# Hybrid decoder block on 8 cores: the residual written into PSUM ahead of the output projection

## The diff under test

The residual `x_own` is loaded into `tok` ahead of the weights of output unit 0 instead of unit 6. ScalarE copies it into BZ once the recurrence gate has been read from there (`rgate_step`). All matmuls of the output projection accumulate into BZ with `start=False`; the read-out of the heads writes BX. The two additions on VectorE are gone, and the squares, the gain of the first half and the last multiplication read PSUM.

```diff
-    + own("rg", 5, 6, 7) + [("rgout",), ("state", 1, 3), ("V", 1, 4, 0, 4), ...
+    + own("rg", 5, 6, 7) + [("rgout",), ("xres",), ("state", 1, 3), ("V", 1, 4, 0, 4), ...
-        OWN, GATE = BX, BZ
+        OWN, GATE, OUTB = BX, BZ, BZ
-        O_BATCH = [BZ[:, 0:HALF], BZ[:, HALF:2 * HALF]]
+        O_BATCH = [BX[:, 0:HALF], BX[:, HALF:2 * HALF]]
# sync
-                if unit == OUT[6]:
+                if unit == OUT[0]:
                     sp.wait_ge(tok_turned, 6)
                     sp.dma_start(tok[:], x_own).then_inc(xres_loaded, 16)
# scalar
+            def place_residual():
+                act.wait_ge(xres_loaded, 16)
+                act.wait_ge(rgate_step, 1)
+                act.activation(OUTB[:], tok[:], ACT.Copy).then_inc(xres_placed, 1)
             def square(h):
-                act.wait_ge(res_ready, h + 1)
-                act.activation(FS[1][:, cols], res[:, cols], ACT.Square, accum_out=fss[:, h:h + 1]).then_inc(fss_ready, 1)
+                act.wait_ge(unit_done, len(UNITS) - 2 * (1 - h))
+                act.activation(FS[1][:, cols], OUTB[:, cols], ACT.Square, accum_out=fss[:, h:h + 1]).then_inc(fss_ready, 1)
# vector
-            def residual(h):
-                cols = slice(h * HALF, (h + 1) * HALF)
-                dve.wait_ge(unit_done, len(UNITS) - 2 * (1 - h))
-                dve.wait_ge(xres_loaded, 16)
-                dve.tensor_tensor(res[:, cols], OWN[:, cols], tok[:, cols], ALU.add).then_inc(res_ready, 1)
-                elif kind == "res":
-                    residual(0)
             dve.wait_ge(gain_loaded, 48)
             dve.wait_ge(y_turned, 2)
-            dve.wait_ge(res_ready, 1)
-            dve.tensor_tensor(og[:, 0:HALF], res[:, 0:HALF], gain[:, 0:HALF], ALU.mult).then_inc(fgain_ready, 1)
             dve.wait_ge(fss_ready, 1)
+            dve.tensor_tensor(og[:, 0:HALF], OUTB[:, 0:HALF], gain[:, 0:HALF], ALU.mult).then_inc(fgain_ready, 1)
             dve.tensor_scalar(fsum[:], fss[:, 0:1], 1.0 / D, EPS, ALU.mult, ALU.add).then_inc(fsum_ready, 1)
-            residual(1)
             dve.wait_ge(frms_ready, 1)
             dve.reciprocal(frin[:], frms[:]).then_inc(frin_ready, 1)
             dve.wait_ge(frin_ready, 1)
-            dve.wait_ge(res_ready, 2)
-            dve.scalar_tensor_tensor(out=res[:, HALF:D], in0=res[:, HALF:D], scalar=frin[:, 0:1], in1=gain[:, HALF:D],
+            dve.scalar_tensor_tensor(out=res[:, HALF:D], in0=OUTB[:, HALF:D], scalar=frin[:, 0:1], in1=gain[:, HALF:D],
# tensor, output units
-                        pe.wait_ge(yp_ready, 1)
+                        pe.wait_ge(xres_placed, 1)
                         pe.wait_ge(tok_lo, 4)
-                            mm = pe.matmul(OWN[:, cols], a[:, 2 * pair + e, :], w[:, slot, e * HALF:(e + 1) * HALF],
-                                           start=(not branch and pair == 0 and e == 0 and i == 0),
+                            mm = pe.matmul(OUTB[:, cols], a[:, 2 * pair + e, :], w[:, slot, e * HALF:(e + 1) * HALF], start=False,
# tensor, read-out
-                pe.wait_ge(rgate_step, 1)
+                pe.wait_ge(yp_ready, 1)
```

More of the change, by code:

```diff
@@ L63 @@
     + own("rg", 2, 3, 4) + [("state", 1, 2), ("tok", 5), ("V", 1, 3, 0, 4), ("level", 3), ("V", 1, 3, 4, 8), ("level", 4)]
-    + own("rg", 5, 6, 7) + [("rgout",), ("state", 1, 3), ("V", 1, 4, 0, 4), ("level", 5), ("V", 1, 4, 4, 8)]
+    + own("rg", 5, 6, 7) + [("rgout",), ("xres",), ("state", 1, 3), ("V", 1, 4, 0, 4), ("level", 5), ("V", 1, 4, 4, 8)]
     + out(0, 1, 2) + [("state", 1, 4), ("level", 6), ("V", 1, 5, 0, 4), ("level", 7), ("V", 1, 5, 4, 8)]
@@ L206, in build_program @@
         gain_loaded = sem("gain_loaded")
-        xres_loaded = sem("xres_loaded")
+        xres_loaded, xres_placed = sem("xres_loaded"), sem("xres_placed")
         out_stored = [sem(f"out_stored{h}") for h in range(2)]
@@ L228, in build_program @@
         y_turned, yhi_ready, ylo_ready = sem("y_turned"), sem("yhi_ready"), sem("ylo_ready")
-        res_ready, fss_ready, fgain_ready = sem("res_ready"), sem("fss_ready"), sem("fgain_ready")
+        fss_ready, fgain_ready = sem("fss_ready"), sem("fgain_ready")
         fin_ready = [sem(f"fin_ready{h}") for h in range(2)]
@@ L520, in _ @@
                     y_turn(args[0])
+                elif kind == "xres":
+                    place_residual()
                 elif kind == "res":
```

## What the kernel has to compute

```python
h = rmsnorm(x, norm1_g)
proj = einsum('btd,de->bte', h, w_in)                 # 1024 -> 6 * 1024
y_pool = causal_multiscale_pool(pool_in, pool_w, pool_scale) * silu(pool_gate)
rec = hgrn2_chunked(silu(q), 1 - f, i_in, log(f))     # gated linear recurrence, 8 heads of 128
y_rec = per_head_rmsnorm(rec) * rec_norm_g * silu(rec_gate)
y = concatenate([y_pool, y_rec], axis=-1)             # 2048 channels
x = x + einsum('bte,ed->btd', y, w_out)               # 2048 -> 1024
return rmsnorm(x, final_norm_g)
```

## Baseline

| | |
|---|---|
| time | 313.28 us |
| profiled execution | 312.64 us; span of its slowest core (core 3) 310.9 us, cores 307.1 to 310.9 us |
| PE busy | 297.5 us (96%) |
| DVE busy | 207.2 us (67%) |
| ACT busy | 133.7 us (43%) |
| mean granted TensorE clock, core 3 | 0.985 |
| loads of weight units | 63 issues of 512 KB, 4.1 us from issue to landing (median) |

### Profiler output for the unedited kernel

One profiled execution on the slowest core, in us unless ns is written; L12 is line 12 of the kernel. 1 busy time (PEld: TensorE's weight loads), 2 busy tenths in 40 slices (PEclk: granted clock), 3 DMA queues, 4 the chain that ended last, 5 costly groups with the idle time before them and its releaser, 6 DMA issues. The chain is left out here.

```text
span 310.9 us, 3877 instructions; the slowest of 8 cores (307.1 to 310.9 us)
## 1 busy us (share of the span) xinstructions
PE 297.5 (96%) x1544; PEld 253.2 (81%) x1544; DVE 207.2 (67%) x216; ACT 133.7 (43%) x159; POOL 31.9 (10%) x18
## 2 busy tenths in 40 slices
PE   6999999999999879999999999999999999999991
PEld 5788888888888759888888888888888889888871
DVE  1599729968798896475564568596385846524584
ACT  3997456121524343453474422344040531404563
POOL 0000000000399591000100000000000000000000
PEclk9799999999999997999999999999999999999998
DMA  6993580322034324544664621351533416351141
GB/s 154 303 316 116 202 264 5 90 113 71 0 134 140 133 70 148 190 135 145 203 196 134 203 67 67 100 176 67 201 76 131 145 57 236 121 185 70 54 149 67
DMA packets 12977, 42.23 MB, mean 136 GB/s; under 512 B 1568, under 2 KB 2848, under 8 KB 12960
## 3 DMA queue, kind: packets, MB, share of 16 engines
q1 hardware_dynamic: 12816, 41.98, 41.4%
q10 hardware_dynamic: 144, 0.01, 0.0%
HBM read 41.46 MB, written 0.52 MB: 135 GB/s over the span
## 5 line engine op out<-in xcount | busy, mean ns | idle before, releaser
L554 DVE TENSOR_TENSOR w_lo<-w_raw,w_hi 128x1024 fp32r<-128x1024 f32 x55 | 81.4, 1494 | 45.5 <-ACT w_hi L381 44.3
L381 ACT ACTIVATE w_hi<-w_raw 128x1024 fp32r<-128x1024 f32 x55 | 57.9, 1058 | 43.3 <-DMA w_raw<-w_units 9.1
L863 PE MATMUL BW<-v_hi,h_hi 128*128 128x512 f32 x128 | 51.9, 406 | 0.0
L863 PE MATMUL BW<-v_lo,h_hi 128*128 128x512 f32 x128 | 50.0, 391 | 0.0
L863 PE MATMUL BW<-v_hi,h_lo 128*128 128x512 f32 x128 | 49.9, 390 | 0.0
L435 ACT ACTIVATE v_pre<-BW,rin 128x512 f32<-128x512 f32 x14 | 9.6, 688 | 47.5 <-PE BW L863 47.4
L863 PEld LDWEIGHTS BW<-v_lo,h_hi 128*128 128x128 f32 x128 | 24.0, 188 | 5.3
L863 PEld LDWEIGHTS BW<-v_hi,h_lo 128*128 128x128 f32 x128 | 24.1, 189 | 4.3
L863 PEld LDWEIGHTS BW<-v_hi,h_hi 128*128 128x128 f32 x128 | 24.1, 188 | 4.2
L416 ACT ACTIVATE FS<-FS 128x1024 f32<-128x1024 f32 x8 | 8.5, 1061 | 20.3 <-DVE FS L603 20.2
L613 DVE TENSOR_TENSOR_SCAN FS<-FS,zero 128x896 f32<-128x896 f32 x8 | 16.2, 2019 | 0.3
(11 more groups left out here) (188 smaller groups left out, 555.5 us busy)
## 6 DMA issues: line engine op xcount, KB each, us to landing
w_raw<-w_units SPq DMA_DIRECT2D x63, 512.0 KB, 4.1
w_raw<-w_first SPq DMA_DIRECT2D x8, 192.0 KB, 9.8
rinB<-gains SPq DMA_DIRECT2D x3, 512.0 KB, 5.1
kT<-x_t SPq DMA_DIRECT2D x2, 512.0 KB, 7.8
kT<-x_t SPq DMA_DIRECT2D x2, 256.0 KB, 5.5
v_own<-x_t SPq DMA_DIRECT2D x1, 512.0 KB, 9.7
S<-x_t SPq DMA_DIRECT2D x1, 512.0 KB, 10.4
Q<-x_t SPq DMA_DIRECT2D x1, 512.0 KB, 11.2
```

Of the source, the lines that this page charges most:

```text
L381: act.activation(split_target(unit, w_hi, v_hi), raw(n), ACT.Copy).then_inc(hi_ready, 1)
L554: dve.tensor_tensor(split_target(unit, w_lo, v_lo), raw(n), split_target(unit, w_hi, v_hi).bitcast(f32), ALU.subtract).then_inc(lo_ready, 1)
L863: mm = pe.matmul(BW[:, t % 2 * HALF:(t % 2 + 1) * HALF], x[:, k, tile], w[:, cols], start=(k == 0 and i == 0), stop=(k == KT - 1 and i == ...
```

## Measured

The kernel needs nearly the same time, 0.34% less.

The median goes from 313.44 us to 312.40 us (20 runs each); the ratio is 0.9966 with a 95% interval of 0.9953 to 0.9980, about 1.07 us less, clear of zero. Medians are over all executions; ratios leave out those in which the cores of one die ran at a lower clock.

A forecast was written before the change was run, and what follows sets the result against it. The prediction took the kernel's end to be bound by a chain behind the second residual addition, not TensorE's speed. Addition with handover 0.72 plus VectorE's lateness 0.38 gave 313.28 - 1.10 = 312.2 us, range 311.6 to 313.0.

The forecast's parts named there:

- VectorE's lateness: Kernel's end: VectorE, busy with the first half's gain and sum, adds the second half's residual late; removing this saves 0.38 us.
- The addition is worth 0.72 us: Kernel's end: taking out the second half's residual addition, with its handover to ScalarE's square, saves 0.72 us.
- The reason given for that lateness: Kernel's end: VectorE had just multiplied the first half by the gain, 0.69 us, and formed its sum.
- TensorE's end stays where it was: Output projection: the last product ends at 304.51 us as before, so the second square can start at 304.54 instead of 305.64.
- The copy, the early load and the swapped banks cost nothing: Before the output projection: copy ends about 248.6, 3.3 us to spare; residual's load opens at 230.31, some 17 us early.
- The adverse way that I named: First output units: the residual's load makes their weights late, TensorE passes on 2.0 us, kernel takes 314.2; slower has chance 0.07.
- Reading PSUM in the last multiplication costs nothing: Last multiplication: reading PSUM instead of SBUF adds nothing, as the addition reading PSUM took 0.69 us for as many columns.

## Looking back

### Why the prediction was right, and which step was not

The main cause: the addition of the residual's second half, with its handover to ScalarE, no longer stands between TensorE's last product and the final norm, and VectorE's lateness ahead of it is gone too. Before, the first store was issued 3.26 us after the last product (mean of eight cores), after the change 2.03 us. With zeros copied into PSUM in place of the residual and both additions put back at the end, the time was that of before again (ratio 1.0003, 0.9981 to 1.0026). The whole kernel went from 313.44 to 312.40 us, ratio 0.9966 (0.9953 to 0.9980).

1. **The addition is worth 0.72 us: right.** With the last weights' load left out of both kernels, so that VectorE was on time, the first store came 2.85 us behind TensorE's last product with the additions and 2.09 without them, the same on all cores within 0.01: 0.76 us.

2. **VectorE's lateness is worth 0.38 us: right for the core that it was read from.** From the last product to the store the change took 3.26 - 2.03 = 1.23 us in the mean; less 0.76 this leaves 0.47 for the lateness, 0.36 on the core that I read, 0.18 on the core with the earliest last weights and 0.65 on those with the latest. That my one core lay near the mean was luck. Measured from the last read-out product, where TensorE's own end counts too, the end became 1.15 us shorter, which leaves 0.39. A part could be had without the change: with the second addition only moved ahead of the first half's gain and sum, the store came 2.99 us behind the last product on every core. The end was 0.31 us shorter than before, but the last weights of that execution were earlier too; the order's own share is an estimated 0.14.

3. **The reason given for that lateness was only its last link.** I put it down to the gain and the sum of the first half, which stood just ahead of the addition. They belong to it, as the order just told shows. But they had slack to give: without the load of the last weights, and with the same order, VectorE was through with them 0.18 us before TensorE's last product ended, and the addition came 0.04 us after it. The chain began with the last weights. Their low-part split on VectorE stood ahead of the first addition; first square, gain, sum and second addition followed in fixed steps. So in the kernel before the store came 6.53 to 6.54 us after the start of the last high-part split on all eight cores. The one core that I read had 0.41 us from the last product's end (304.51) to the second addition (304.92) and the store 3.16 us behind the product; on the cores with the latest weights the store came 3.44 us behind it, and on one of them VectorE began the addition 0.68 us after the product. The Trainium skill, page "PSUM — Partial Sum Buffer", section "Engine vs sequencer instructions", calls the queues of ScalarE and VectorE strictly first in, first out. The timelines agree: in the kernel before, the first half was complete on TensorE at 301.80 us on core 3, and its addition came only at 303.37, behind the split begun at 302.22.

4. **TensorE's end stays where it was: nearly right.** I took the 304.54 us of the old trace for the new kernel. In the mean the last product moved by 0.07 us (10.75 to 10.82 us behind the last read-out product), but on the slowest profiled core by 0.73 (10.67 to 11.40), where the last weights took 4.30 us to land against 3.31 before and TensorE waited for their low part. So on that core the end became only 0.39 us shorter (13.83 to 13.44). Whether the change has a part in this stays open: from the freeing of the raw buffer to the last split it took 3.57 and 3.40 us in the means of the two executions with the old middle of the kernel, and 3.71 and 3.73 in the two with the new one, but single cores ran from 3.19 to 3.93 and from 3.25 to 4.40, and one execution of each kernel can't part an effect of 0.2 us from chance. The change took VectorE out of the way behind the last weights, not the weights; on cores where they are late they now set the end through TensorE, 5.13 us ahead of the store.

5. **The copy, the early load and the swapped banks cost nothing: right as far as the runs can tell.** The copy ended 3.28 us before the first output unit (3.3 foreseen). With the additions put back behind all of this, the time was 313.34 us, ratio 1.0003 (0.9981 to 1.0026), and the fixed 6.54 us behind the last split returned. The adverse way that I named, late weights of the first output units, did not come about: from the last turned piece, behind which the residual's load is issued, to the first output unit it is 22.2 us, and from there to the last read-out product 41.9, on every core of both kernels.

6. **Reading PSUM in the last multiplication costs nothing: right.** It took 0.75 us from SBUF and 0.75 from PSUM.

One thing on the accumulation onto ScalarE's data. The Trainium skill, page "PSUM — Partial Sum Buffer", section "The four PSUM rules", says that a write by ScalarE does not touch the marks by which a product without the start flag adds or overwrites; it adds where an earlier product has left the mark set. Here the gate's products have written both halves of BZ before, so by that rule they add, and no extra product is needed to make them. No run here shows the marks themselves. The flag has no price that the trace shows: the first two products of the output projection took 0.61 us with it (on the first of them) in the kernel before and 0.62 us without it after.

### What to carry to other kernels

Ahead of a final norm, work that can be put in front of the last accumulation (a residual, a bias) leaves the chain behind it by its full length and handover, here 0.76 us for 512 columns, if a bank is free early and an engine idles there. Read what sets the tail from several cores: an event from which the end keeps the same distance on all of them lies on its chain, and here that was the split of the last weights, not the last product. It is a link and not yet the cause: after the change the store keeps 2.03 us from the last product on every core, and on some the late weights still set when that product ends. Taking the suspected wait away settles it, as leaving out the last load did here. On an engine that works in order, a late split delays everything behind it, so move or remove what stands between it and the last step.

### What was unexpected in the hardware

- A wait can cost after it is met. With the second addition moved ahead of gain and sum, VectorE was idle when the last product ended, and still began 0.24 us later, with two wait instructions of its sequencer (0.05 us each and the gaps between) in the chain. In the kernel without the last load, where the same two waits stood ahead of the addition and it was idle too, but had just done the sum, it began after 0.04 us. Which property of the order makes the difference stays open.
- The slowest core is mostly decided long before the change acts. The first output unit began between 247.4 and 253.5 us over the cores of the six profiled executions, a spread of 6 us, against a gain of 1.1. The last weights' landing adds its own: their buffer came free 3.9 us behind the read-out on every core, and the start of their split came at 7.10 to 7.83 us before and 7.35 to 8.30 us after.
